# Weights of a four-layer trunk converted to bf16 copies in DRAM ahead of the layers

## The edit

All weights of mixers and FFNs are first copied from the float32 inputs into bf16 tensors in DRAM, by 36 transfers issued on GpSimd at the head of the prologue. Their semaphores form a ring of their own with 40 slots, which the barriers between passes leave out (the last one, with full=True, does not). The passes load their weights from these copies, through SP instead of GpSimd, with a ring "w" of 8 semaphores. The order in memory, the bf16 tiles in SBUF and all computation stay as they are. mod_w is still converted on its way to SBUF.

```diff
@@ -171,9 +171,13 @@
         self._record(ev, reads, writes)
         return ev
 
-    def dma(self, eng, out, in_):
-        rs = self.rings[eng.name]
-        slot = rs["ring"][rs["i"] % self.dma_K]
+    def dma(self, eng, out, in_, ring=None, ring_size=None):
+        key = eng.name if ring is None else eng.name + ":" + ring
+        if key not in self.rings:
+            n = ring_size or self.dma_K
+            self.rings[key] = {"ring": [{"sem": self.new_sem("dma" + key.replace(":", "_")), "n": 0} for _ in range(n)], "i": 0}
+        rs = self.rings[key]
+        slot = rs["ring"][rs["i"] % len(rs["ring"])]
         rs["i"] += 1
         sid = slot["sem"]
         waits = self._collect(eng, [in_], [out], -1)
@@ -188,20 +192,22 @@
         self._record(ev, [in_], [out])
         return ev
 
-    def wait_all(self, eng):
+    def wait_all(self, eng, full=False):
         waits = {}
         for e in self.engs:
             if e.count > 0 and e is not eng:
                 self._need(eng, (e.sem_id, e.count), waits)
-        for rs in self.rings.values():
+        for key, rs in self.rings.items():
+            if key.endswith(":cv") and not full:
+                continue
             for slot in rs["ring"]:
                 if slot["n"] > 0:
                     self._need(eng, (slot["sem"], 16 * slot["n"]), waits)
         self._emit_waits(eng, waits)
 
-    def barrier(self):
+    def barrier(self, full=False):
         for e in self.engs:
-            self.wait_all(e)
+            self.wait_all(e, full)
 
     def mm(self, out, lhsT, rhs, start=True, stop=True):
         return self.op(self.pe, lambda: self.nc.tensor.matmul(out.ap, lhsT.ap, rhs.ap, start=start, stop=stop),
@@ -394,12 +400,16 @@
         self.ropetab = T(nc.dram_tensor("ropetab", [2, 128, SEQ], F32, kind="Internal").ap(), 2)
         self.gates = T(nc.dram_tensor("gates", [DEPTH * 2, D], F32, kind="Internal").ap(), DEPTH * 2)
         self.odiff = T(nc.dram_tensor("odiff", [SEQ, 512], BF16, kind="Internal").ap(), NT)
+        self.wb = {}
+        for name, shape in (("ev_w_in", [2, D, EV_COLS]), ("ev_w_out", [2, D, D]), ("od_w_in", [2, D, OD_COLS]),
+                            ("od_w_out", [2, D, D]), ("ffn_w_in", [DEPTH, D, 2 * DFF]), ("ffn_w_out", [DEPTH, DFF, D])):
+            self.wb[name] = T(nc.dram_tensor(name + "_b16", list(shape), BF16, kind="Internal").ap(), shape[0])
 
         with ExitStack() as st:
             self.S = Sched(nc, st)
             self.pp = PsumPool(self.S, st)
             self.build(st)
-            self.S.barrier()
+            self.S.barrier(full=True)
 
     def cv(self, name, rows=128):
         o, n = COFF[name]
@@ -449,9 +459,34 @@
         ap = src.h[t * 128:(t + 1) * 128, :]
         return src.v(ap, [t] if subs else None)
 
+    def convert_weights(self):
+        S = self.S
+        nl = self.dbg.get("nlayers", DEPTH)
+
+        def conv(name, j, nsplit):
+            src = self.din[name]
+            dst = self.wb[name]
+            rows = src.h.shape[1]
+            step = rows // nsplit
+            for i in range(nsplit):
+                r0 = i * step
+                r1 = rows if i == nsplit - 1 else (i + 1) * step
+                S.dma(S.pool, dst.s(j)[j, r0:r1, :], V(src.h[j, r0:r1, :], src.bufs), ring="cv", ring_size=40)
+        for l in range(nl):
+            jl = l // 2
+            if l % 2 == 0:
+                conv("ev_w_in", jl, 2)
+                conv("ev_w_out", jl, 1)
+            else:
+                conv("od_w_in", jl, 2)
+                conv("od_w_out", jl, 1)
+            conv("ffn_w_in", l, 4)
+            conv("ffn_w_out", l, 2)
+
     def prologue(self):
         S = self.S
         nc = self.nc
+        self.convert_weights()
         with ExitStack() as st:
             ct = S.sb([128, 8], F32, stack=st)
             S.dma(S.sp, ct[:], self.din["c_t"][:])
@@ -534,9 +569,11 @@
                 S.dma(S.sp, self.ropetab.s(0)[0, :, sl], cs[:])
                 S.dma(S.sp, self.ropetab.s(1)[1, :, sl], sn[:])
 
-    def load_w(self, wt, src_t, src_ap_fn, nk):
+    def load_w(self, wt, name, j, r0, nk, c0=None, c1=None):
+        src = self.wb[name]
         for k in range(nk):
-            self.S.dma(self.S.pool, wt.s(k)[:, k, :], V(src_ap_fn(k), src_t.bufs))
+            ap = src.h[j, r0 + k * 128:r0 + (k + 1) * 128, :] if c0 is None else src.h[j, r0 + k * 128:r0 + (k + 1) * 128, c0:c1]
+            self.S.dma(self.S.sp, wt.s(k)[:, k, :], V(ap, (src.bufs[j],)), ring="w")
 
     def norm_front(self, ctx, x_src, x_subs, g):
         S = self.S
@@ -769,15 +806,15 @@
         with ExitStack() as st:
             w1 = S.sb([128, 8, 2 * DFF], BF16, nsub=12, stack=st)
             w2 = S.sb([128, NCHUNK_FF, D], BF16, nsub=NCHUNK_FF, stack=st)
-            fw = self.din["ffn_w_in"]
+            fw = self.wb["ffn_w_in"]
             for blk in range(6):
                 c0 = blk * 4
                 ncol = min(4, NCHUNK_FF - c0) * 128
                 for part in range(2):
                     col0 = part * DFF + c0 * 128
-                    S.dma(S.pool, w1.s(blk * 2 + part)[:, :, col0:col0 + ncol],
-                          V(fw.h[l, :, col0:col0 + ncol].rearrange("(k p) n -> p k n", p=128), fw.bufs))
-            self.load_w(w2, self.din["ffn_w_out"], lambda k: self.din["ffn_w_out"].h[l, k * 128:(k + 1) * 128, :], NCHUNK_FF)
+                    S.dma(S.sp, w1.s(blk * 2 + part)[:, :, col0:col0 + ncol],
+                          V(fw.h[l, :, col0:col0 + ncol].rearrange("(k p) n -> p k n", p=128), (fw.bufs[l],)), ring="w")
+            self.load_w(w2, "ffn_w_out", l, 0, NCHUNK_FF)
             cw = S.sb([128, 3, NCHUNK_FF], F32, stack=st)
             S.dma(S.sp, cw[:], self.din["convw_c"][l])
             cb = S.sb([128, NCHUNK_FF], F32, stack=st)
@@ -866,8 +903,8 @@
         with ExitStack() as st:
             win = S.sb([128, 8, EV_COLS], BF16, nsub=8, stack=st)
             wout = S.sb([128, 8, D], BF16, nsub=8, stack=st)
-            self.load_w(win, self.din["ev_w_in"], lambda k: self.din["ev_w_in"].h[jl, k * 128:(k + 1) * 128, :], 8)
-            self.load_w(wout, self.din["ev_w_out"], lambda k: self.din["ev_w_out"].h[jl, k * 128:(k + 1) * 128, :], 8)
+            self.load_w(win, "ev_w_in", jl, 0, 8)
+            self.load_w(wout, "ev_w_out", jl, 0, 8)
             gwx = S.sb([32, 256], BF16, stack=st)
             S.dma(S.pool, gwx[:], self.din["gatew_ext"][jl])
             normw = S.sb([128, 128], F32, stack=st)
@@ -1062,7 +1099,7 @@
         stb = [self.pp.banks[4], self.pp.banks[5]]
         with ExitStack() as st:
             win = S.sb([128, 8, 1536], BF16, nsub=8, stack=st)
-            self.load_w(win, self.din["od_w_in"], lambda k: self.din["od_w_in"].h[jl, k * 128:(k + 1) * 128, 0:1536], 8)
+            self.load_w(win, "od_w_in", jl, 0, 8, 0, 1536)
             normw = S.sb([128, 128], F32, stack=st)
             S.dma(S.sp, normw[:], V(self.din["diff_norm_w"].h[jl:jl + 1, :].partition_broadcast(128), self.din["diff_norm_w"].bufs))
             S.ts(normw[:], normw[:], 1.0 - lam_init, None, ALU.mult)
@@ -1183,8 +1220,8 @@
         with ExitStack() as st:
             win = S.sb([128, 8, 2048], BF16, nsub=8, stack=st)
             wout = S.sb([128, 8, D], BF16, nsub=8, stack=st)
-            self.load_w(win, self.din["od_w_in"], lambda k: self.din["od_w_in"].h[jl, k * 128:(k + 1) * 128, 1536:3584], 8)
-            self.load_w(wout, self.din["od_w_out"], lambda k: self.din["od_w_out"].h[jl, k * 128:(k + 1) * 128, :], 8)
+            self.load_w(win, "od_w_in", jl, 0, 8, 1536, 3584)
+            self.load_w(wout, "od_w_out", jl, 0, 8)
             normw = S.sb([128, 128], F32, stack=st)
             S.dma(S.sp, normw[:], V(self.din["hgrn_norm_w"].h[jl:jl + 1, :].partition_broadcast(128), self.din["hgrn_norm_w"].bufs))
             lbr = S.sb([128, 512], F32, stack=st)
```

## The program it belongs to

```python
D_MODEL, SEQ, DEPTH, D_FF = 1024, 4096, 4, 2816      # w_in of an even mixer: 2320 columns, odd: 3584
for l in range(DEPTH):
    mod = (silu(c) @ mod_w[l] + mod_b[l])[:, None, :]          # mod_w[l]: 1024 x 6144
    sh1, sc1, g1, sh2, sc2, g2 = jnp.split(mod, 6, axis=-1)
    h = rms_norm(x, norm_mix_w[l]) * (1.0 + sc1) + sh1
    y = even_mixer(h, ...) if l % 2 == 0 else odd_mixer(h, ...)    # h @ w_in ... @ w_out
    x = x + g1 * y
    h = rms_norm(x, norm_ffn_w[l]) * (1.0 + sc2) + sh2
    x = x + g2 * conv_ffn(h, ffn_w_in[l], ..., ffn_w_out[l])   # 1024 x 5632, 2816 x 1024
return rms_norm(x, final_norm_w)
```

## Baseline

| | us |
|---|---|
| median of 2 runs | 14598.83 |
| the two runs | 14415.69, 14781.96 |
| the profiled execution's own time | 14415.58 |
| its span (slowest core, core 4) | 14414.3 |
| spans of the cores | 14186.1 to 14414.3 |
| PE busy | 9112.9 (63%) |
| DVE, ACT, POOL busy | 5255.1, 4912.8, 2599.7 |

### Its profile

One profiled execution on the slowest core, in us unless ns is written; L12 is line 12 of the kernel. 1 busy time (PEld: TensorE's weight loads), 2 busy tenths in 40 slices (PEclk: granted clock), 3 DMA queues, 4 the chain that ended last, 5 costly groups with the idle time before them and its releaser, 6 DMA issues.

```text
span 14414.3 us, 165282 instructions; the slowest of 8 cores (14186.1 to 14414.3 us)
## 1 busy us (share of the span) xinstructions
PE 9112.9 (63%) x48800; PEld 4392.5 (30%) x49628; DVE 5255.1 (36%) x12744; ACT 4912.8 (34%) x9285; POOL 2599.7 (18%) x4310
## 2 busy tenths in 40 slices
PE   2455558865665555388855557996566555555995
PEld 1223324422332222144322223442233322222442
DVE  0343335542211333255533334544221133333453
ACT  0233322324565433233223322222445533332222
POOL 0122211121111112211111121112111122221111
PEclk6677779978888777699977777887877767777886
DMA  9211141110001011411121113111000111104103
GB/s 155 63 42 42 40 82 53 46 49 18 18 8 31 34 42 40 87 39 53 44 57 46 39 51 71 42 47 48 18 18 8 24 41 38 38 34 81 53 36 120
DMA packets 259663, 683.48 MB, mean 47 GB/s; under 512 B 25240, under 2 KB 83672, under 8 KB 258784
## 3 DMA queue, kind: packets, MB, share of 16 engines
q0 software_dynamic: 143712, 311.56, 9.6%
q1 hardware_dynamic: 115072, 361.29, 7.6%
HBM read 661.30 MB, written 163.61 MB: 57 GB/s over the span
## 4 chain that ended last, share of the span: by engine, by line
PE 51%; DVE 15%; ACT 12%; issue 9%; DMA 8%; POOL 3%; DVEq 0%; ACTq 0%; another core or an unknown queue 0%; POOLq 0%; SPq 0%
PE p L207 51%; ACT t L232 11%; DVE t L259 7%; DVE t L236 4%; DVE t L250 3%; POOL t L236 2%; DMA t<-mod_w 2%; DMA t<-ffn_w_in 2%; ACT t L264 1%; DVE t L249 1%; DMA t<-xres 1%; DMA t<-ffn_w_out 1%; DVE t L273 1%; PE p L211 1%; DMA t<-od_w_in 1%
## 5 line engine op out<-in xcount | busy, mean ns | idle before, releaser
L207 PE MATMUL p<-t 128*128 128x512 bf16 (+6 forms) x45216 | 8784.4, 351 | 3484.7 <-ACT t L264 664.4
L207 PEld LDWEIGHTS p<-t 128*128 128x128 bf16 (+1 forms) x46044 | 4090.1, 107 | 8164.6 <-issue 6250.2
L236 POOL TENSOR_TENSOR t<-t 128x512 f32<-128x512 f32 (+2 forms) x1760 | 1758.7, 1005 | 7778.0 <-DVE t L236 3234.3
L232 ACT ACTIVATE t<-p 128x512 bf16<-128x512 f32 (+4 forms) x3612 | 1939.0, 562 | 1782.3 <-PE p L207 1584.9
L232 ACT ACTIVATE t<-t 128x512 f32<-128x512 f32 (+6 forms) x2227 | 1217.2, 553 | 3480.3 <-DVE t L259 1757.9
L259 DVE SCALAR_TENSOR_TENSOR t<-t 128x512 f32<-128x512 f32 (+5 forms) x4016 | 1706.4, 444 | 899.2 <-ACT t L232 684.8
L236 DVE TENSOR_TENSOR t<-p,t 128x512 f32<-128x512 f32 (+4 forms) x1280 | 758.0, 603 | 2562.5 <-PE p L207 1881.4
L211 PE MATMUL p<-t 128*128 128x128 bf16 x3584 | 356.5, 275 | 1649.4 <-DVE t L249 1276.0
L264 ACT COPY t<-p 128x512 f32<-128x512 f32 (+2 forms) x1152 | 702.9, 610 | 1217.9 <-PE p L207 581.2
L232 ACT ACTIVATE t<-p,t 128x128 bf16<-128x128 bf16 x1280 | 584.8, 457 | 1144.2 <-DVE t L250 664.1
L265 POOL COPY t<-t 128x2 f32<-128x2 f32 (+1 forms) x1792 | 428.3, 239 | 2734.4 <-ACT t L264 2340.4
(11 more groups left out here) (25 smaller groups left out, 886.5 us busy)
## 6 DMA issues: line engine op xcount, KB each, us to landing
t<-xres SPq DMA_DIRECT2D x544, 512.0 KB, 3.5
xres<-t POOLq DMA_DIRECT2D x256, 512.0 KB, 2.9
t<-mod_w POOLq DMA_DIRECT2D x24, 2048.0 KB, 22.2
t<-ffn_w_in POOLq DMA_DIRECT2D x40, 1024.0 KB, 43.6
t<-x SPq DMA_DIRECT2D x64, 512.0 KB, 4.1
t<-ffn_w_out POOLq DMA_DIRECT2D x88, 256.0 KB, 11.4
t<-ropetab SPq DMA_DIRECT2D x64, 256.0 KB, 2.7
out<-t POOLq DMA_DIRECT2D x32, 512.0 KB, 3.8
```

The lines of the kernel that those rows point to most:

```text
L207: return self.op(self.pe, lambda: self.nc.tensor.matmul(out.ap, lhsT.ap, rhs.ap, start=start, stop=stop), [lhsT, rhs], [out])
L232: return self.op(self.act, lambda: self.nc.scalar.activation(out.ap, in_.ap, func, **kw), reads, writes)
L236: return self.op(e, lambda: e.h.tensor_tensor(out.ap, in0.ap, in1.ap, op), [in0, in1], [out])
```

## Measured

Change in run time: +3.8%.

The kernel takes 15301.89 us (median of 11 runs, 14915.93 to 15435.73), beside 14655.45 us of the kernel before (10 runs, 14356.29 to 14781.96). Each of the 11 runs took longer than each of the 10. Some executions of either kernel have a die whose cores show a lower granted clock and take some per cent longer, as die 1 in the profile of before (0.793, and 0.816 on die 0), and over the other executions alone the ratio is 1.0383, with a 95% interval of 1.0309 to 1.0457: slower. The time lies outside the predicted range of 14500 to 15200 us; the direction was forecast. The two profiles are compared on core 0, whose granted clock behind the modulation is 0.82 in both: 14186.5 us before and 14902.0 us after, 715.5 us more.

What follows compares the result with a forecast made beforehand. The prediction took transfers to bound the kernel where the change acts: 14415 us of the profiled execution, plus 715 us for the conversion, less 300 us saved at the starts of passes, gives 14830 us, between 14500 and 15200 us.

Steps and rivals of the forecast that it cites:

- the direction: Whole kernel: slower, by 2.9% in the sum; chances 0.72 slower by over 2%, 0.18 within 2%, 0.10 faster by over 2%.
- The prediction's mechanism: Prologue: 36 conversions issued on GpSimd ahead of mod_w, queue served in order, so mod_w comes after all; 715 us added.
- The prediction's way to the other side: Conversions and mod_w share queues, conversions run on under the first passes, only the saving stays: about 14100 us; faster by over 2%: 0.10.
- the price of the conversion: Prologue: writing 101.8 MB at 155 GB/s, 657 us, taken as 715 us because source and destination both use the memory.
- a surcharge of 58 us: Prologue: the step from 657 to 715 us for a DRAM-to-DRAM copy, which no profile row showed.
- The saving: Starts of passes: half the weight bytes read, 657 us of loading becomes about 330; some 330 us saved, less 30, leaves 300.
- its 330 us: Starts of passes: saving from loading all weights, 101.8 MB as bf16, without conversion, before 30 us is taken off.
- the 30 us that the prediction took off: Starts of passes: loads of x now stand behind the weights on SP's queue; 30 us off the saving.
- the start of the sum: Whole kernel: 14415 us of the profiled execution, to which the conversion was added and from which the saving was taken.
- The dearest case that the prediction worked out: Whole kernel: conversion at 950 us and 250 us saved, giving 15115 us.

## Afterwards

### Why the prediction was wrong

The kernel is slower because every weight is read, converted and written once more, 305.4 MB of traffic on each core, and because PE's first work, the modulation, stands behind it in line: on core 0 the modulation ended at 1270 us in place of 337 us, 933 us later. The faster loads gave back 217 us of that, and 715.5 us remained.

The prediction's mechanism, that the conversion comes ahead of mod_w and nothing hides it, was right. In the change as it is, GpSimd itself stands in the way: it waits for each piece of a tensor before it issues the next, and issues mod_w at 911.91 us. But these waits are not the cause. With a buffer for each piece mod_w was issued at 20.4 us, and PE still waited 972.7 us for it, so the queue serves in order. The prediction's way to the other side, that conversions and mod_w share the queue, is closed by this.

The step that failed is the price of the conversion, 715 us in the sum and 933 us measured. It was scaled by bytes written, at the 155 GB/s of mod_w's loads (657 us), with a surcharge of 58 us, which no row gave, for writing to DRAM. What is limited is the sum of bytes read from DRAM and written to it. The conversion moved 305.4 MB in 931 us; a plain copy of half the rows moved 203.6 MB in 634 us; the same conversion into SBUF read 203.6 MB in 607 us: 328, 321 and 336 GB/s. mod_w's loads only read, so 155 GB/s written stand for twice that in traffic, while each byte that the conversion writes to DRAM stands for three. By that count the page before already gave an estimate: 305.4 MB at 310 GB/s, twice the 155 GB/s written in its first 360 us, are 985 us. Neither the conversion in itself, nor its long rows, nor writing to DRAM as such was the reason.

The saving, 300 us in the sum, came to 217 us. At an FFN the issue of the loads fell from about 105 to 55 us, and the four FFN passes became 167 us shorter (45, 40, 42 and 39 us). The prediction counted all weights by bytes, so 106 of its 330 us fall to those of the mixers, as if their loads stood open too; the six mixer passes gave 51 us together. At the start of the first odd mixer, for one, PE's gap only went from 38.1 to 34.3 us, and a load of the rope table ended it. Part of the FFN's gain also went back, as the prediction had it: the loads of x now start at 2798 us, behind the 34 loads of weights that start at 2741 us, and PE starts some 12 us after the last of these is issued, where it was 4 us before. If the other three FFNs are like this one, that is near the 30 us that the prediction took off.

The third term that was off is the start of the sum, 14415 us: one execution, the shorter of the two that were on record, while the median of the kernel before over ten runs is 14655.45 us, 240 us more. With 933 and 217 us on 14415 the sum gives 15131 us, and with the prediction's own 715 and 300 us on 14655 it gives 15070 us, both in the stated range. With 14655 and 933 us together it leaves the range (15288 us), and with all three terms as measured it is 15371 us, beside the measured 15301.89 us. The dearest case that the prediction worked out, 950 us and 250 us saved, was near what conversion and saving came to; it too started from 14415 us.

Whether the place in line is all of the cost was tried too. With the conversions behind mod_w, ahead of the first pass, the first pass ended 817 us late instead of 921: its loads, on a queue of their own, took turns packet by packet with conversions of 21.5 KB a packet and moved only 13 GB/s. With one piece issued for each tile it ended 406 us late. So about half of the conversion can be hidden by pacing, and the rest returned as longer loads of x and of the rope tables. Even the paced form costs more than the 206 us that the later passes save: its cores at a granted clock of 0.81 took some 200 us more than such cores of the kernel before. Smaller packets, spread over all engines, were not tried.

### What to carry to other kernels

Price a copy from DRAM to DRAM by the sum of what it reads and writes, against the traffic that a stretch of pure loads shows, and not by the bytes that the page counts. A one-time conversion pays only if what it takes off loads that are open on the critical path is more than its own time; here each weight is loaded once, so the conversion moved 305.4 MB to save the passes 101.8 MB of reading. A second queue did not protect small loads from a bulk transfer here: they shared the engines packet by packet, and one small packet went through for each bulk packet of 21.5 KB. Add a forecast of a change to the time of a typical run: the one profiled here was 240 us shorter than the median.

### What the runs showed of the hardware

- DRAM traffic of one core, with all eight at it, had one limit for reads and writes together: 328 GB/s for a converting copy, 321 GB/s for a plain copy, 336 GB/s for a converting load to SBUF.
- Two queues on the same DMA engines were served one packet each in turn, by the counts: 1977 packets of the conversion (42.44 MB) beside 1974 of SP's loads (5.29 MB) in 400 us. A load of 4 KB took 283.6 us to land.
- Transfers on GpSimd's queue were served in order: with mod_w issued at 20.4 us, behind 36 conversions, its first block landed at 972.7 us.
- Transfers whose access pattern has 2 or 4 as its outermost size kept the DMA engines at a share of 0.14 or 0.29, and wrote 27 or 51 GB/s where the plain form wrote 110.
